# A decoder step's expert layer: gate matmuls spread over twelve U groups, V in 32 equal groups

### What is the reference?

```python
def one_block(xb):
    q = (xb @ wq).reshape(blk, PEER_HEADS, 2, KEY_DIM)
    s = jnp.einsum('thcd,hcnd->thcn', q, keys)
    sv, si = lax.top_k(s, PEER_TOPK)
    cand = (sv[:, :, 0, :, None] + sv[:, :, 1, None, :]).reshape(blk, PEER_HEADS, PEER_TOPK * PEER_TOPK)
    best, pos = lax.top_k(cand, PEER_TOPK)
    i1 = jnp.take_along_axis(si[:, :, 0], pos // PEER_TOPK, axis=-1)
    i2 = jnp.take_along_axis(si[:, :, 1], pos % PEER_TOPK, axis=-1)
    expert = i1 * N_KEYS + i2
    gate = jax.nn.softmax(best, axis=-1)
    h = jnp.einsum('thkd,td->thk', u_tab[expert], xb)
    coef = (gate * jax.nn.gelu(h)).astype(xb.dtype)
    return jnp.einsum('thk,thkd->td', coef, v_tab[expert])
```

### Which lines change?

The gates are made in twelve groups instead of three: six batches in each, one behind every half tile but two. GpSimd makes no one-hots any more. VectorE makes one unweighted one-hot of a batch whole, and of the weighted one two tokens fused; the other two are compared on VectorE and weighted on ScalarE. A batch's gates go into the tiles that are through their gelu (76, and four more with each group), and the rest of the columns is stored. A tile's gelu is written, for the tokens whose gates are stored already, to a temporary that VectorE multiplies in (`gate_tile`), and for the others to its place. One U group is left behind the gates. V runs in 32 equal groups; the last is ordered by output chunk, with the results, squares and sums behind its halves. The first V blocks go to banks 4 to 7. Some tiles change their place in memory.

```diff
-GGROUPS = 3
-UREST = UGATED + GGROUPS
-BEFORE, DURING = RING * UGATED, RING * GGROUPS
+WGROUPS = 12
+GROUP_BATCHES = BATCHES // WGROUPS
+ULAST = UGATED + WGROUPS
+BEFORE = RING * UGATED
+HOT_FUSED = 2
+BARE_HALVES = ((1, 4), (3, 4))
...
 GpSimd
-                    def odd_onehot(k):
...
+                    full_groups(FIRST["U"] + 1, GROUPS["U"] - 1 + GROUPS["V"])
...
 TensorE
+                    def gates_of(g, i):
+                        b = i % 2
+                        k = GROUP_BATCHES * g + (i - GROUP_BATCHES * UGATED)
                         pe.wait_ge(onehots, k + 1)
+                        pe.wait_ge(hot_weighted, k + 1)
+                        pe.wait_ge(spread_kept, k + 1)
                         for t in range(4):
                             last = nc.tensor.matmul(bank[4 + b][:, t * P:(t + 1) * P], one1[b][:, t, :],
                                                     one2[b][:, t, :], start=True, stop=True)
                         last.then_inc(spread, 1)
...
+                    with pe.Fori(UGATED, ULAST) as g:
+                        i = 0
+                        for s in range(RING):
+                            pe.wait_ge(evacuated, RING * g + (EVAC["U"] + s - RING + 1))
+                            for k0, wh, wl, n in halves("U", g, s):
...
+                                if (s, k0) not in BARE_HALVES:
+                                    gates_of(g, i)
+                                    i += 1
+                    u_group(GROUPS["U"] - 1)
...
+                    pe.wait_ge(c_low_out, NKEYS)
+                    for s in range(RING):
+                        if s == RING - 1:
+                            norm_sum(pe, 1, 0, 4)
+                        for c0, wh, wl, signal in halves("V", GROUPS["V"] - 1, s):
+                            c = 2 * s + c0 // RING
+                            for slot in range(RING):
+                                last = block_product(c, slot, wh[:, slot, :], wl[:, slot, :], stop=(slot == RING - 1))
+                            last.then_inc(half_done, signal)
+                            if c == KC - 2:
+                                norm_sum(pe, 1, 4, 6)
                     norm_sum(pe, 1, 6, KC).then_inc(sums, 1)
...
 ScalarE
+                    def weigh_hot(k):
+                        act.wait_ge(hot_seconds, k + 1)
+                        for t in range(HOT_FUSED, 4):
+                            c = 4 * k + t
+                            last = A(one2[k % 2][:, t, :], one2[k % 2][:, t, :], ACT.Identity, scale=selT[:, 2, c:c + 1])
+                        last.then_inc(hot_weighted, 1)
                     def keep_spread(k):
+                        j = BEFORE + RING * (k // GROUP_BATCHES)
                         act.wait_ge(spread_out, k + 1)
+                        A(acts[:, j:NKEYS, 4 * k:4 * k + 4],
+                          bank[4 + k % 2][:, :].rearrange("p (t i) -> p i t", t=4)[:, j:P, :], ACT.Copy)\
                             .then_inc(spread_kept, 1)
...
                             if half == 1:
+                                if n >= RING:
+                                    act.wait_ge(tile_gated, n - RING + 1)
+                                last = A(ungated[s][:, 0:tokens], bank[s][:, 0:tokens], ACT.Gelu_apprx_tanh)
+                                if tokens < T:
+                                    last = A(acts[:, BEFORE + n, tokens:T], bank[s][:, tokens:T], ACT.Gelu_apprx_tanh)
+                                last.then_inc(evacuated, 1)
+                            if (s, 4 * half) not in BARE_HALVES:
+                                keep_spread(k)
+                                if k + 2 < BATCHES:
+                                    weigh_hot(k + 2)
+                                k += 1
...
 VectorE
                     def onehots_of(k):
+                        b, f = k % 2, HOT_FUSED
+                        V.tensor_tensor(one2[b][:, f:, :], hot_iota.unsqueeze(1).to_broadcast([P, 4 - f, P]),
+                                        selT[:, 1, 4 * k + f:4 * k + 4].unsqueeze(2).to_broadcast([P, 4 - f, P]),
+                                        ALU.is_equal).then_inc(hot_seconds, 1)
+                        for t in range(f):
+                            c = 4 * k + t
+                            V.tensor_scalar(one2[b][:, t, :], hot_iota, selT[:, 1, c:c + 1], selT[:, 2, c:c + 1],
+                                            ALU.is_equal, ALU.mult)
+                        V.tensor_tensor(one1[b][:, :, :], hot_iota.unsqueeze(1).to_broadcast([P, 4, P]),
+                                        selT[:, 0, 4 * k:4 * k + 4].unsqueeze(2).to_broadcast([P, 4, P]),
+                                        ALU.is_equal).then_inc(onehots, 1)
                     def weigh(k):
+                        j = BEFORE + RING * (k // GROUP_BATCHES)
+                        dve.wait_ge(evacuated, EVAC["U"] + j)
+                        a = acts[:, 0:j, 4 * k:4 * k + 4]
...
+                    def gate_tile(n):
+                        tokens = 4 * min(GROUP_BATCHES * (n // RING + 1), BATCHES)
+                        dve.wait_ge(spread_kept, 2 + tokens // 4)
+                        dve.wait_ge(evacuated, EVAC["U"] + BEFORE + n + 1)
+                        a = acts[:, BEFORE + n, 0:tokens]
+                        V.tensor_tensor(a, a, ungated[n % RING][:, 0:tokens], ALU.mult).then_inc(tile_gated, 1)
...
                     for k in range(BATCHES):
                         dve.wait_ge(spread, k + 1)
                         weigh(k)
                         if k + 2 < BATCHES:
                             onehots_of(k + 2)
+                        done, i = RING * (k // GROUP_BATCHES), k % GROUP_BATCHES
+                        if i == GROUP_BATCHES - 1:
+                            gate_tile(done)
+                            gate_tile(done + 1)
+                        if k >= GROUP_BATCHES and i == 0:
+                            gate_tile(done - 2)
+                            gate_tile(done - 1)
```

More of the change, by code:

```diff
@@ L116 @@
 BATCHES = T // 4
-GGROUPS = 3
-UREST = UGATED + GGROUPS
-BEFORE, DURING = RING * UGATED, RING * GGROUPS
[L120 to L128, removed]
+WGROUPS = 12
[4 more added lines that the diff above has]
+BARE_HALVES = ((1, 4), (3, 4))
+X_KEYS = 48
 QCOLS = TILES * P
@@ L178, in place @@
             return nc.alloc_sbuf_tensor_at(name, [P] + list(shape), dt, offset=start + 4 * offset)
-        o_x = (NKEYS + DURING) * T
+        o_x = NKEYS * T
         xh = place("xn_high", o_x, [KC, T], F32R)
@@ L205, in build @@
         iota16 = keep("iota16", [TOPK])
-        iota_tiles = keep("iota_tiles", [P])
-        routed = place("routed", NKEYS * T, [TILES, 3, HK])
+        o_routed = cursor[0]
+        routed = keep("routed", [TILES, 3, HK])
         denom = keep("denom", [TILES * HEADS])
+        o_sel = cursor[0]
         selT = keep("selT", [3, T])
-        o_one = cursor[0]
         one1 = [keep(f"one1_{b}", [4, P]) for b in range(2)]
         one2 = [keep(f"one2_{b}", [4, P]) for b in range(2)]
-        ungated = [place(f"ungated{s}", o_one + s * T, [T])[:, :] for s in range(RING)]
+        ungated = [place(f"ungated{s}", o_routed + s * T, [T])[:, :] for s in range(RING)]
         offs, at = {}, 0
@@ L241, in build @@
         yb_flat = place("yb_flat", offs["yb_high"], [CA * T])[:, :]
-        gates = place("gates", NKEYS * T, [KC, T])[:, :, :]
+        gates = place("gates", o_routed, [KC, T])[:, :, :]
         acc = over("acc", "rg", KC)
@@ L278, in build @@
         assert o_r + 12800 <= o_res
-        c_high = place("c_hi", o_x + KC * T, [RING, T], F32R)
-        c_low = place("c_lo", o_x + KC * T + RING * T, [RING, T], F32R)
+        c_high = place("c_hi", o_sel, [RING, T], F32R)
+        c_low = place("c_lo", o_sel + RING * T, [RING, T], F32R)
+        c_bank = [(c + RING) % KC for c in range(KC)]
         bank = [ctx.enter_context(nc.psum_tensor(f"bank{i}", [P, 512], F32)) for i in range(8)]
@@ L568, in _ @@
                     narrow_group("KEYS", 0)
-                    full_groups(FIRST["U"] + 1, UGATED - 1)
-                    def odd_onehot(k):
[L573 to L600, removed]
+                    full_groups(FIRST["U"] + 1, GROUPS["U"] - 1 + GROUPS["V"])
                     next_low_parts(pool)
@@ L795, in _ @@
                     pe.wait_ge(turned_out, 1)
[L796 to L805, removed]
@@ L806, in _ @@
-                    with pe.Fori(UREST, GROUPS["U"]) as g:
-                        u_group(g)
-                    def block_product(c, slot, wh, wl, start=False, stop=False):
[L810 to L821, removed]
-                                last.then_inc(half_done, signal)
@@ L824, in vb_group @@
[L824 to L833, removed]
@@ L835, in vc_group @@
-                    def vc_group(g, end=False):
-                        for s in range(RING):
-                            for c0, wh, wl, signal in halves("VC", g, s):
-                                for c in range(4):
```

(197 more changed lines are left out.)

58 lines of the change are left out of this document (13 added, 45 removed), and 3 rows, old and new, of the table SECTIONS.

### Where does the old version spend its time?

The page is one execution under the profiler, slowest core; times in us unless marked ns, Lnnn a source line. Parts: engine busy times, 40 slices in busy tenths (PEclk is TensorE's granted clock), DMA queues, the critical chain, the costliest instruction groups (busy, mean ns, idle before and its releaser), DMA issues. The chain is left out here.

```text
span 2898.1 us, 58908 instructions
## 1 busy us (share of the span) xinstructions
PE 2670.1 (92%) x19546; PEld 2621.1 (90%) x19546; DVE 1637.9 (57%) x3379; ACT 1384.3 (48%) x2689; POOL 2233.1 (77%) x1819
## 2 busy tenths in 40 slices
PE   7889999999778999999978898999997799999997
PEld 6889889999668999999878898999996699999997
DVE  4686234993885344333656852259928843443336
ACT  4654544445223455554646545444442244554555
POOL 5888667998767878888757876679986678788886
PEclk8999999999999999999989999999999999999999
DMA  4445554454113555555444456545551135555553
GB/s 157 137 137 162 150 167 144 151 160 154 52 38 104 164 154 166 182 166 164 143 137 141 135 156 162 160 139 159 152 152 37 45 123 161 158 161 183 166 166 128
DMA packets 126244, 411.09 MB, mean 142 GB/s; under 512 B 20016, under 2 KB 24496, under 8 KB 125360
## 3 DMA queue, kind: packets, MB, share of 16 engines
q1 hardware_dynamic: 120160, 403.38, 45.3%
q10 hardware_dynamic: 5968, 6.22, 0.9%
HBM read 403.32 MB, written 6.22 MB: 141 GB/s over the span
## 5 line engine op out<-in xcount | busy, mean ns | idle before, releaser
L544 POOL TENSOR_TENSOR w_low<-raw,w_high 128x512 fp32r<-128x512 f32 x1450 | 1987.1, 1379 | 520.3 <-ACT w_high L875 446.4
L875 ACT ACTIVATE w_high<-raw 128x512 fp32r<-128x512 f32 x1266 | 797.0, 633 | 1044.7 <-PE bank L612 1030.0
L610 PE MATMUL bank<-xn_high,w_high 128*128 128x288 f32 x3456 | 1046.6, 303 | 92.8 <-POOL w_low L544 61.7
L611 PE MATMUL bank<-xn_low,w_high 128*128 128x288 f32 x3456 | 1032.4, 299 | 0.0
L612 PE MATMUL bank<-xn_high,w_low 128*128 128x288 f32 x3456 | 1028.2, 298 | 0.0
L610 PEld LDWEIGHTS bank<-xn_high,w_high 128*128 128x128 f32 x3456 | 660.6, 191 | 106.3 <-POOL w_low L544 70.8
L612 PEld LDWEIGHTS bank<-xn_high,w_low 128*128 128x128 f32 x3456 | 662.0, 192 | 0.0
L611 PEld LDWEIGHTS bank<-xn_low,w_high 128*128 128x128 f32 x3456 | 661.2, 191 | 0.2
L1595 DVE TENSOR_TENSOR c_lo<-acts,c_hi 128x288 fp32r<-128x288 f32 x352 | 381.1, 1096 | 446.5 <-ACT c_hi L1089 446.5
L610 PE MATMUL bank<-c_hi,w_high 128*128 128x288 f32 x2048 | 609.1, 297 | 10.0 <-DVE c_lo L1595 9.9
L612 PE MATMUL bank<-c_hi,w_low 128*128 128x288 f32 x2048 | 605.8, 296 | 0.0
(11 more groups left out here) (237 smaller groups left out, 2431.8 us busy)
## 6 DMA issues: line engine op xcount, KB each, us to landing
raw<-w_u SPq DMA_DIRECT2D x256, 512.0 KB, 3.5
raw<-w_v SPq DMA_DIRECT2D x256, 512.0 KB, 3.5
raw<-w_in_t SPq DMA_DIRECT2D x136, 512.0 KB, 3.5
raw<-w_q SPq DMA_DIRECT2D x32, 512.0 KB, 3.5
raw<-w_ab SPq DMA_DIRECT2D x32, 256.0 KB, 3.1
raw<-w_c SPq DMA_DIRECT2D x16, 512.0 KB, 3.5
raw<-w_out_t SPq DMA_DIRECT2D x16, 512.0 KB, 3.8
raw<-w_first SPq DMA_DIRECT2D x12, 512.0 KB, 3.8
```

The source lines that it names most:

```text
L544: nc.gpsimd.tensor_tensor(w_low[slot][:, :, :], raw[s][:, 4 * half:4 * half + 4, :], w_high[slot][:, :, :].bitcast(F32), ALU.subtract)\
L610: nc.tensor.matmul(out, high, m_high, start=start, stop=False)
L611: nc.tensor.matmul(out, high, m_low, start=False, stop=False)
L875: A(w_high[2 * (s % 2) + half][:, :, :], raw[s][:, 4 * half:4 * half + 4, :], ACT.Copy)\
```

### How fast was the old version?

| | before |
|---|---|
| time, median of 3 runs (lowest to highest) | 2899.95 us (2898.25 to 2900.65) |
| profiled execution: its own time | 2899.97 us |
| profiled execution: its span | 2898.1 us |
| PE busy | 2670.1 us (92%) |
| DVE busy | 1637.9 us (57%) |
| ACT busy | 1384.3 us (48%) |
| POOL busy | 2233.1 us (77%) |

### Did it help?

Run time went down by 5.1%.

The changed kernel takes 2752.96 us (median of 4 runs, 2750.38 to 2754.37) against 2899.1 us for the kernel before beside it: a ratio of 0.9494, with a 95% interval of 0.948 to 0.9508.

The account below looks back on a forecast made before the run. The prediction held that TensorE does not bound the gate stages, where VectorE makes the one-hot tiles and TensorE idles 88 us. It summed 2900 - 73 (idle time regained) + 8 (waits ending V) = 2835 us, range 2808 to 2868.

Parts of the forecast that it names:

- the idle time of TensorE, 88 us: TensorE's idle time in the two layers' gate stages, 45.5 + 42.3 us; about 73 us of it was to come back.
- the gate batch: TensorE's time for one batch of gates, taken as (121.5 - 37.7) / 72 = 1.16 us.
- A group of four tiles and six batches: Between expert selection and V: TensorE needs 12.6 us for tiles and 7 us for gates, 19.5 us a group.
- 15 us because two gated tiles in a row might hold a batch up: Deduction for tight last groups in the gates, 6 to 8 us a layer, leaving 88 - 15 = 73 us.
- 14 to 19 us a group: VectorE's work per group in the gates, 2.3 us a batch plus four gated tiles; fits, last groups tight.
- 8 us for new waits at the end of V: Last V group waits for all four low parts, 2.5 us, and for squares, 1.5 us; 8 us over both layers.

### Why was the prediction right in its mechanism and wrong in its size?

The prediction said that TensorE idles while the gates are made, that the change fills this time with U tiles, and that 2835 us come out. The place and the cause were right. The main cause of the measured 146 us is the spreading: with the old way of making the one-hots (by VectorE and GpSimd), and only the batches spread over twelve groups beside the new V (32 equal groups), the kernel takes 2752.91 us, as much as the changed one, where the new V alone takes 2895.74 us. With the spreading alone undone in the changed kernel, it takes 2836.88 us.

The forecast took the idle time of TensorE, 88 us, for the most that could come back. That was the step that failed. From the first gate to V the two layers took 592.0 us before and 457.4 after, 134.6 us less. Of that, 95.9 us were idle (296.8 - 248.6 and 295.2 - 247.5). Of the 8 us that this is above the forecast's 88, 5.6 us are the wait at the start of V, and the rest lies in the second layer's first 10 us of gates, which the window that the forecast read (from 2180 us on) left out. The other 38.7 us were time in which TensorE counted as busy: the same 1,812 recorded matmuls kept it busy 248.6 and 247.5 us when scattered, and 228.7 us in an unbroken stream. So the gate batch was mis-sized: the forecast divided busy time (121.5 us less twelve tiles, by 72 batches) and got 1.16 us, and in the stream it is (228.7 - 51.5 x 3.14) / 72 = 0.93 us, 33 us less over 144 batches. A group of four tiles and six batches, put at 19.5 us, takes 4 x 3.14 + 6 x 0.93 = 18.1 us.

Two things lengthen the busy time of scattered work. The record of a matmul is longer than the step to the next one: in the stream tile matmuls start every 0.131 us (3.14 / 24) and are recorded with 0.295 us, so the last one ahead of a wait counts with its whole length. And the granted clock fell to its lower level of 1.2 GHz in places. One of them, in the kernel before, came right behind a wait of 2.13 us: TensorE's tile matmuls then started 0.24 us apart, and from 858.99 us on 0.13 us apart again (the first line is a window with PE clock 0.59, the others are matmuls with start, duration and in brackets the idle time before):

```profile
855.00:858.00 3.00, 2.74 (x13) 2.77 (x14) 1.75 (x6) 0.34 (x1) 1.03 (x3) 0.59 0.30 119
```

```profile
855.26 1.78 PE L791 MATMUL bank<-one,one 128*128 128x128 f32 x8 [2.13 <-issue]
...
857.07 0.44 PE L611 MATMUL bank<-xn_low,w_high 128*128 128x288 f32 x1
857.31 0.44 PE L612 MATMUL bank<-xn_high,w_low 128*128 128x288 f32 x1
...
858.99 0.30 PE L610 MATMUL bank<-xn_high,w_high 128*128 128x288 f32 x1
859.12 0.30 PE L611 MATMUL bank<-xn_low,w_high 128*128 128x288 f32 x1
```

The mean clock of the stretch was 0.97 before and 1.00 after; as an estimate, this is worth at most 0.03 x 296.8 = 9 us of the 20 us in one layer. The two effects together made the gate matmuls alone cover 84.2 us before and 76.0 after. The kernel with the batches packed into three groups and the one-hots made by VectorE and ScalarE separates them in part: in its first gate stage TensorE is busy 114.6 us for 856 records at a mean clock of 0.99, where the kernel before is busy 121.5 us for 861 records at 0.94, and the pace of the unbroken stream would give some 104 us (72 x 0.93 + 280 / 24 x 3.14). So, as an estimate, 11 of the 17 us in that stage go with the scattering and 6 with the clock.

The trace had a hint: the gate stage's clock of 0.94 stood in the row that the forecast used. The Trainium skill, page "Perfetto Trace Analysis", section "Identifying the Most-Contended Engine", warns that matmul busy time is a poor measure of how near TensorE is to its limit, since matmuls are pipelined, and points to the weight loads. The two traces agree in direction: the weight loads cover 240.7 us before and 228.7 after, 12 us apart instead of 20, so they are off as well, but less.

Next, the forecast took off 15 us because two gated tiles in a row might hold a batch up. Nothing was held up: TensorE is busy in every one of the 228.7 us. VectorE was estimated at 14 to 19 us a group and measured 167.4 / 12 = 14.0 in the mean; cut into twelve equal parts of 17.9 us, the stretch of the gates shows it busy 12.8 to 16.3 us in each. Even with 192.1 us of VectorE work in place of 167.4, when it weighted all one-hots by itself, the kernel took 2752.54 us. Each batch has two buffers and two half tiles of time, which may have taken up the variation; no run isolates this.

Last, the forecast added 8 us for new waits at the end of V. They came about as sized: TensorE waits 2.4 us for VectorE's last low part of the activations and 1.1 us for a square in each layer, 7 us in both. What was left out is that the old V waited too, 2.2 us a layer (418.0 - 415.8), and that V starts better behind spread gates: as a whole it became 6.5 us shorter in the traces. When V alone was changed, it became only 1.6 us shorter in the trace, and the kernel 3.6 us. In that kernel TensorE ran 743 matmuls at a mean clock of 0.98 in the first 100 us of V, after a wait of 2.7 us; in the changed kernel there is no such wait, and it ran 758 at 1.00. A new wait has to be set against those that the removed code had.

With the terms as measured: 2900 - 134.6 - 6.5 - 4.6 (ahead of the gates, spread between executions) = 2754 us.

What limited the packed gates before is shown in part. With three groups and the one-hots made by VectorE and ScalarE, VectorE is busy 140.7 of 142.7 us, so there VectorE is the limit, at 1.98 us a batch. With the one-hots of the kernel before, made by VectorE and GpSimd, a batch took 2.30 us and neither VectorE (141.1 of 167 us) nor GpSimd (111.6) was full. In the timeline of the kernel before, TensorE's gates start as GpSimd's four one-hots end (782.48 + 2.33 = 784.81 us; columns are start, duration, engine, line, operation, and in brackets the idle time before):

```profile
782.48 2.33 POOL L578 TENSOR_SCALAR one<-iota,selT 128x128 f32<-128x128 f32 x4
...
783.16 0.46 DVE L1568 TENSOR_TENSOR acts<-acts,bank 128x304 f32<-128x304 f32 x1
...
784.14 1.36 DVE L1561 TENSOR_SCALAR one<-bank,selT 128x128 f32<-128x128 f32 x4
784.91 1.13 PE L791 MATMUL bank<-one,one 128*128 128x128 f32 x8 [2.11 <-issue]
```

The profile names no releaser ("issue"), and 25.4 us of TensorE's idle time before gate matmuls in the first layer's gate stage carry that name. That GpSimd's one-hots, which have a single buffer, are behind all of it is read from such places and was not isolated.

### What carries over to other kernels?

When an engine that is the limit elsewhere idles in one stage behind a chain on other engines, thin that chain out among the limiting engine's own work before making the chain faster: here spreading gave 143 us, and a faster way of making the one-hots, worth 59 us while the batches were packed, was worth nothing behind it. The Trainium skill, page "Perfetto Trace Analysis", section "Optimization Strategy", says that where the most contended engine changes over time, interleaving those regimes may improve performance, in addition to work within each. The case's numbers agree.

Where the other engines keep up, as here, the gain of such a step is not the idle time but the stage's length less the same instructions' time at their pace in an unbroken stretch, so take the cost of an instruction from its start-to-start distance there, not from busy time in the stage that is to be mended.

### What was not expected of the hardware?

A product of two tensors in SBUF on VectorE was held until a GpSimd instruction beside it had ended. In the kernel whose VectorE makes all one-hots, pairs of products of only 128x24 elements took 1.39 and 1.41 us and ended as GpSimd's subtraction ended (for the first, 747.26 + 1.31 = 748.57, and 747.21 + 1.39 = 748.60). The shortest of the four products took 0.17 us and the longest 1.32 us:

```profile
747.21 1.39 DVE L1489 TENSOR_TENSOR acts<-acts,ungated 128x24 f32<-128x24 f32 x2
747.26 1.31 POOL L535 TENSOR_TENSOR w_low<-raw,w_high 128x512 fp32r<-128x512 f32 x1 [1.14 <-ACT w_high L1006]
...
751.32 1.41 DVE L1489 TENSOR_TENSOR acts<-acts,ungated 128x24 f32<-128x24 f32 x2
751.34 1.35 POOL L535 TENSOR_TENSOR w_low<-raw,w_high 128x512 fp32r<-128x512 f32 x1 [1.14 <-ACT w_high L1006]
```

In the changed kernel the same pairs fall just ahead of GpSimd's subtraction and take 0.27 us:

```profile
746.34 0.27 DVE L1505 TENSOR_TENSOR acts<-acts,ungated 128x24 f32<-128x24 f32 x2
746.69 1.28 POOL L535 TENSOR_TENSOR w_low<-raw,w_high 128x512 fp32r<-128x512 f32 x1 [1.15 <-ACT w_high L1017]
```

It goes the other way as well. In the first of these two kernels the next pair, 128x48, took only 0.31 us, and the subtraction that began 0.03 us behind it took 1.43 us:

```profile
765.35 0.31 DVE L1489 TENSOR_TENSOR acts<-acts,ungated 128x48 f32<-128x48 f32 x2
765.38 1.43 POOL L535 TENSOR_TENSOR w_low<-raw,w_high 128x512 fp32r<-128x512 f32 x1 [1.14 <-ACT w_high L1006]
```

The Trainium skill, "GPSIMD Engine Reference", section "1. Specifications", says that GpSimd shares its SBUF interfaces with VectorE and contends with VectorE instructions that have two SBUF inputs. The traces agree and show a size: over 1.1 us on a pair that takes 0.27. In the kernel with all one-hots on VectorE it cost nothing, since VectorE had room.
